# A scheduler's same-engine wait at changes of TensorE's array shape, kept only for row tiles that share PSUM banks

## The diff under test

The last step of the scheduler, which turns dependencies into waits, is altered. Before, any PE operation whose mode differed from that of the PE operation just before it waited on PE's own semaphore for that operation to end. After, a PE operation waits on PE's semaphore only where it depends (same tile read or written, here a PSUM bank) on an earlier PE operation, both have 32-row tiles, and their modes differ. Order, costs and instructions are as before.

```diff
         for e in self.ENGS:
-            prev = None
             seen = {}
             for o in self.prog[e]:
                 last = {}
...
                     elif x.eng == "pe" and e == "pe":
                         assert idx[x.pos] < idx[o.pos]
+                        if x.mode[0] == 32 and o.mode[0] == 32 and x.mode != o.mode:
+                            if ("e", "pe") not in last or idx[last[("e", "pe")].pos] < idx[x.pos]:
+                                last[("e", "pe")] = x
                     else:
                         k = ("e", x.eng)
                         if k not in last or idx[last[k].pos] < idx[x.pos]:
                             last[k] = x
-                if e == "pe" and prev is not None and prev.mode != o.mode:
-                    last[("e", "pe")] = prev
-                prev = o
                 o.deps = []
```

## The program it belongs to

```python
def _layer(x, ...):
    h = _rmsnorm(x, norm1_g)
    z = h @ w_in                                    # 1024 -> 4096
    zb, zc, zv, zu, ga, gs = split(z)
    conv_out = conv3_causal(zc * zv)                # 512 channels
    ya = zb * conv_out
    # S5: 32 groups of 16 channels, each drives a 64-wide complex diagonal state
    #   state_t = Abar*state_{t-1} + Bbar u_t ;  ys = Re(C . state) + D*u
    ys, hr, hi = _s5(zu, ...)
    gy = gelu(ys)
    ys = gy * sigmoid(gy @ w_glu + b_glu)
    m = sigmoid(ga) * (ya @ w_branch[:512]) + sigmoid(gs) * (ys @ w_branch[512:])
    x = x + m @ w_out
    gate, up = split(_rmsnorm(x, norm2_g) @ w_gate_up)     # 1024 -> 2 x 2816
    return x + (silu(gate) * up) @ w_down
```

## The kernel as it stood

| | before |
|---|---|
| time, median of 3 | 3812.64 us (3804.02 to 4328.46) |
| time of the profiled execution | 3804.12 us |
| span of the profiled execution, slowest core | 3801.3 us |
| PE busy | 3553.0 us, 93% |
| DVE busy | 2013.7 us, 53% |
| ACT busy | 1122.1 us, 30% |
| chain that ended last, PE's share | 85% |
| granted TensorE clock, mean of the slowest core | 0.981 |

### One profiled run, no edit

One profiled execution on the slowest core, in us unless ns is written; L12 is line 12 of the kernel. 1 busy time (PEld: TensorE's weight loads), 2 busy tenths in 40 slices (PEclk: granted clock), 3 DMA queues, 4 the chain that ended last, 5 costly groups with the idle time before them and its releaser, 6 DMA issues.

```text
span 3801.3 us, 66327 instructions; the slowest of 8 cores (3786.9 to 3801.3 us)
## 1 busy us (share of the span) xinstructions
PE 3553.0 (93%) x23739; PEld 1986.8 (52%) x23936; DVE 2013.7 (53%) x3848; ACT 1122.1 (30%) x2074; POOL 279.7 (7%) x518
## 2 busy tenths in 40 slices
PE   5699998999999999999879999889998999989998
PEld 2344444444444444444346666556665566656665
DVE  6885238822587227852268722776227862275323
ACT  3334023421244122440234412244122441223212
POOL 1000000000000000000000000000000000000000
PEclk9899999999999999999989999999999999999999
DMA  5244543434434443444534444344443434333443
GB/s 112 40 76 68 80 70 66 77 63 76 70 75 73 77 67 57 87 72 78 99 90 82 73 78 62 57 78 72 77 64 57 88 68 76 59 64 69 74 78 80
DMA packets 97230, 277.97 MB, mean 73 GB/s; under 512 B 14096, under 2 KB 22160, under 8 KB 96912
## 3 DMA queue, kind: packets, MB, share of 16 engines
q0 software_dynamic: 72576, 243.30, 39.0%
q1 hardware_dynamic: 24336, 30.42, 2.5%
HBM read 506.97 MB, written 9.98 MB: 136 GB/s over the span
## 4 chain that ended last, share of the span: by engine, by line
PE 85%; issue 4%; DVE 4%; DMA 3%; ACT 2%; SPq 1%; DVEq 0%; ACTq 0%
PE ps L399 85%; DVE PRS L410 1%; DMA X<-xp 1%; DMA PRS<-chd 1%; ACT SCR L403 1%; DVE GS L816 1%; DVE H L416 0%; DMA SCV<-scv 0%; DVE R L410 0%; ACT WBF L403 0%; DMA SST<-sst 0%; ACT R L403 0%; DVE X L410 0%; DVE HBF L410 0%; SPq L382 0%
## 5 line engine op out<-in xcount | busy, mean ns | idle before, releaser
L399 PE MATMUL ps<-H,RING 128*128 128x384 bf16 (+2 forms) x12041 | 2181.7, 339 | 73.1 <-ACT SCR L403 19.7
L399 PEld LDWEIGHTS ps<-H,RING 128*128 128x128 bf16 x12160 | 1183.3, 98 | 1019.3 <-issue 123.3
L399 PE MATMUL ps<-R,RING 128*128 128x512 bf16 (+2 forms) x6353 | 1182.6, 339 | 29.9 <-ACT SCR L403 16.5
L403 ACT ACTIVATE SCR<-ps 128x384 f32<-128x384 f32 (+2 forms) x840 | 428.1, 514 | 1880.7 <-PE ps L399 1858.5
L399 PEld LDWEIGHTS ps<-R,RING 128*128 128x128 bf16 x6400 | 626.1, 98 | 524.4 <-issue 43.4
L410 DVE TENSOR_TENSOR R<-SCR,ps 128x272 bf16<-128x272 f32 (+2 forms) x520 | 297.9, 583 | 903.4 <-PE ps L399 845.0
L450 POOL DMA_DIRECT2D RING<-wseq x504 | 266.3, 529 | 3478.5 <-PE ps L399 3366.7
L410 DVE TENSOR_TENSOR X<-X,ps 128x384 f32<-128x384 f32 (+2 forms) x480 | 280.0, 583 | 441.6 <-PE ps L399 437.4
L403 ACT ACTIVATE H<-X 128x384 bf16<-128x384 f32 (+2 forms) x360 | 192.9, 543 | 234.7 <-DVE X L410 217.5
L410 DVE TENSOR_TENSOR PRS<-PRS 128x256 f32<-128x256 f32 (+2 forms) x436 | 207.8, 484 | 63.6 <-DMA PRS<-chd 40.6
L410 DVE TENSOR_TENSOR SCR<-SCR,ps 128x272 f32<-128x272 f32 (+1 forms) x320 | 183.8, 582 | 78.5 <-PE ps L399 57.6
(11 more groups left out here) (69 smaller groups left out, 1175.0 us busy)
## 6 DMA issues: line engine op xcount, KB each, us to landing
RING<-wseq POOLq DMA_DIRECT2D x376, 512.0 KB, 5.4
RING<-wseq POOLq DMA_DIRECT2D x64, 384.0 KB, 4.4
RING<-wseq POOLq DMA_DIRECT2D x64, 320.0 KB, 4.2
X<-xp SPq DMA_DIRECT2D x8, 512.0 KB
PRS<-chd SPq DMA_DIRECT2D x32, 128.0 KB
yp<-SCR SPq DMA_DIRECT2D x16, 256.0 KB, 7.2
X<-xp SPq DMA_DIRECT2D x16, 256.0 KB
yp<-SCR SPq DMA_DIRECT2D x16, 192.0 KB, 1.9
```

Source lines behind the costliest of these rows:

```text
L399: return S.op("pe", lambda e: e.matmul(out, lhsT=lhsT, rhs=rhs, start=start, stop=stop, **kw), reads=reads, writes=writes, mode=pmode(lhsT ...
L403: return S.op("act", lambda e: e.activation(out=out, in_=in_, func=func, **kw), reads=reads, writes=writes, cost=180.0 + 0.83 * numel(out) ...
```

## Timing with the edit

Run time went down by 0.99%.

The ratio of after to before is 0.9901, with a 95% interval of 0.9871 to 0.993. It compares 3768.28 and 3771.22 us after with 3804.02 to 3812.64 us before; the runs in which one die had a lower granted clock, which lift the median of the four timed runs after to 3976.35 us, are left out. It hides a spread: core 7 gained 17.7 us and core 4 gained 49.7 us. In the other executions of the kernel before that are kept, the mean span lay between 3793.1 and 3800.9 us, and for the other kernels with more than one such execution it moved by 1 to 4 us, so a difference of a few us is noise. The granted clock of the slowest core was 0.981 before and 0.980 after.

A forecast was written before the change was run, and what follows sets the result against it. PE was taken to bound the kernel nearly everywhere (93% busy). About 275 changes at 0.15 us of idle give 41 us; with 10 to 20% coming back, about 36 us remain: 3775 us, range 3738 to 3808.

The forecast's parts named there:

- The main cause: PE, at changes between wide and narrow array shapes: removing its waits on itself saves about 36 us on the path, 1%.
- The price of a change before: At each change of array shape on PE: about 0.15 us of idle plus 0.16 us of lost overlap, 0.31 us.
- the 0.38 us of one row: Wide matmul after a narrow run in the mixer: a record seems missing, so idle is about 0.15 us, not 0.38.
- What of it returns: At PE's shape changes: likelier only the idle, 275 x 0.15 = 41 us, because the array still empties itself first.
- the other case: At PE's shape changes: the lost overlap returns as well as the idle, 275 x 0.31 = 85 us; held less likely.
- The count: Changes of shape on PE: 192 over 8 mixers, some 80 in kernel preparation and sample steps, about 275 in all.
- What comes back: Where PE then waits for ScalarE or the state scan: 10 to 20% of the gain comes back, leaving about 36 us.
- The strongest way to the other side: At each change the array's own emptying and weight load outlast the semaphore's round trip; nothing saved, ScalarE slightly worse: 3820 us.

## Review

### Why the prediction was right

The time moved as forecast: the forecast was 3775 us and about 36 us less, the measured ratio of 0.9901 is some 38 us, and 3768 to 3771 us lies in the range of 3738 to 3808 us.

**The main cause, right.** The kernel got faster because PE no longer stands still at changes of array shape until its own last matmul has ended and a semaphore has told it. Each wait removed was worth 0.217 us on a change with nothing else to wait for: 46.4 to 47.2 us over 213 to 218 such changes on each of the eight cores. Putting the waits back only on the way into the narrow shapes left 11.8 us of the 32.8 us of mean span, putting them back only on the way out left 18.0 us; the two make 29.8 us. And 690 waits added where the shape doesn't change cost 191.9 us, 0.31 us each where one can be read singly.

**The price of a change before, right.** Idle of 0.15 us plus a lost overlap of 0.16 us was forecast, 0.31 us. The start-to-start times give 0.31 us on the way into a narrow shape, 0.34 us on the way out of the 32-row one, and the added waits between wide groups the same 0.31 us. The suspicion that the 0.38 us of one row held a lost record was right too: a core with complete records shows 8 matmuls and 0.16 us there.

**What of it returns, mis-sized.** The prediction took only the idle, 0.15 us, to be the likelier gain, and the whole 0.31 us as the other case. The runs lie between: 0.21 to 0.22 us return, the idle of 0.15 us in full and 0.07 us of the lost overlap of 0.16 us. Without the wait the first narrow matmul starts 0.07 us before its wide predecessor ends in the records, but 0.10 us later than a wide one would have started, so a change of shape has a cost of its own. The Trainium skill, "TensorEngine Tiling (Array Packing)", section "Key Properties", says that changing the tiling mode drains the array. By the 0.07 us of overlap this trace shows less than an emptying to the recorded end; those ends are modelled, and the 0.10 us is what can be measured.

**The count, nearly right.** About 275 changes were forecast, 263 are in the trace. It was not foreseen that at 45 to 50 of them PE was waiting for something else in any case, so that next to nothing was gained there.

**What comes back, too small.** 10 to 20% of the gain was forecast to be lost to waits for ScalarE and the state scan. PE's waits for ScalarE and for VectorE, which does the scan, grew by 12.8 us in the mean of the cores, more than a quarter of the 47 us. The clearest single case is at the stage that reads the scanned states, on core 7: PE arrives 1.06 us earlier and waits 5.13 us where it waited 4.07 us, the gain of five changes given back at one point. All waits of this kind give 2.4 of the 12.8 us in the mean; the rest is spread over other waits. The loads from DRAM that VectorE also waits for in these stretches were not the reason: with them replaced in both kernels the difference in mean span was 33.7 us, as against 32.8 us with them.

So two errors offset each other: 263 changes at 0.217 us would be 57 us rather than 41 us, and what hides or comes back is 24 us of mean span rather than 5 us. That the sum met the measured time so closely is luck; that the waits themselves are the cause, and that the gain is about 1%, was foreseen.

**The strongest way to the other side** was that the array's own emptying is longer than the semaphore's way, so that nothing is saved. It did not come: 0.217 us were saved at a change, and what is left of it is the 0.10 us that the way into a narrow shape still costs.

What stays open: the split of the 0.10 us between weight load and array, and how much the waits for ScalarE alone would give if VectorE were faster; no run was made for either. Nor was one made without the 64 waits that the new rule keeps, so nothing here shows that the row tiles that share PSUM banks need them.

### What to carry to other kernels

PE waiting on its own semaphore paid for the tail of its last matmul as well as for the semaphore's way; for 512-column matmuls that was 0.31 us a time here. Price such a wait from start to start in the timeline, since the list of waits showed only part of it (8.2 us on a core whose gaps shrank by 47 us): lost overlap isn't idle time, and short gaps are left out. Where the order on the engine already gives what the wait is for, as the new rule takes it to do at 202 of the 266 waits, take the wait out; then look at which other engine the faster one runs into, because that is where a quarter of this gain ended.

### What the runs showed that was not expected

- The change's own cost and the wait's cost don't add up: the wait takes 0.31 us with or without a change of shape, and the change alone 0.10 us on the way into a narrow shape.
- Four small broadcast loads for each layer's preparation hold up VectorE, which has its instructions in a fixed order: replacing them by short copies, with which the S5 part computes other factors, took 24.0 us off the mean span of the kernel before (3794.8 to 3770.8 us) and 24.9 us off that of the kernel after (3762.0 to 3737.1 us). After the change, core 7 shows VectorE idle for 9.60 us ahead of the first instruction that reads them, as the timeline of all engines has it:

```profile
1508.24 9.26 SPq L381 DMA_DIRECT2D PRS<-chd  x4
...
1521.60 1.29 DVE L409 TENSOR_TENSOR PRS<-PRS 128x512 f32<-128x512 f32 x2 [9.60 <-DMA PRS<-chd]
```

- The records of cores 2 and 4 hold 23739 matmuls where the other six hold 23936, in the kernels before and after alike; in the two kernels with half of the waits put back, which were run at another time, it is cores 0 and 6. In the mixer the first matmul of a wide group behind a narrow one is among the missing, wait or no wait, which makes an idle time of 0.16 us look like 0.38 us before, and one of 0.16 us appear after where a complete core shows none. Timeline of PE after, core 2:

```profile
557.24 1.06 PE L398 MATMUL ps<-R,WBF 32*128 32x128 bf16 x32
558.46 1.67 PE L398 MATMUL ps<-H,RING 128*128 128x512 bf16 x7 [0.16 <-PE ps L398]
```
